# One layer step with a mixture of experts: register loads placed ahead of a wait, the order of gathers and adds, a table sum moved in part to GpSimd, and idle products

**Profile.** The page is one execution under the profiler, slowest core; times in us unless marked ns, Lnnn a source line. Parts: engine busy times, 40 slices in busy tenths (PEclk is TensorE's granted clock), DMA queues, the critical chain, the costliest instruction groups (busy, mean ns, idle before and its releaser), DMA issues. The chain is left out here.

```text
span 2781.2 us, 48997 instructions
## 1 busy us (share of the span) xinstructions
PE 2620.3 (94%) x16668; PEld 1450.8 (52%) x16669; DVE 1369.1 (49%) x2153; ACT 929.7 (33%) x1404; POOL 730.1 (26%) x860
## 2 busy tenths in 40 slices
PE   7997999998999899999999979899999999999988
PEld 4564888874666656666666646533333333233334
DVE  3333332333757587872211147356666655556644
ACT  3213333333424210001100022155555555555541
POOL 1000211210534100000000001355555555555530
PEclk8998999999989999999999989999999999999998
DMA  6530100011011111211210423299888998999946
GB/s 249 214 121 15 27 16 16 16 54 49 24 31 46 32 35 29 70 35 35 97 34 16 172 90 117 96 315 312 291 280 286 348 338 279 341 309 355 319 109 247
DMA packets 161847, 407.77 MB, mean 147 GB/s; under 512 B 19139, under 2 KB 106255, under 8 KB 133433
## 3 DMA queue, kind: packets, MB, share of 16 engines
q1 hardware_dynamic: 135521, 336.95, 33.0%
q0 software_dynamic: 26208, 69.27, 10.4%
HBM read 343.19 MB, written 75.95 MB: 151 GB/s over the span
## 5 line engine op out<-in xcount | busy, mean ns | idle before, releaser
L2694 PE MATMUL ps<-big 128*32 x1248 | 551.9, 595 | 2.4 <-DVE big L2873 1.6
L2695 PE MATMUL ps<-xT,big 128*32 128x512 f32 x1248 | 551.9, 595 | 0.0
L2616 POOL DMA_INDIRECT big<-u_rows,big x312 | 324.4, 1040 | 139.4 <-issue 71.3
L1760 PE MATMUL ps<-big 128*128 128x352 f32 x1152 | 346.7, 461 | 5.7 <-SPq L1696 5.7
L2788 ACT ACTIVATE xT<-big 128x1024 f32 x312 | 311.0, 1047 | 0.0
L2694 PEld LDWEIGHTS ps<-big 128*32 128x32 f32 x1248 | 136.7, 110 | 332.3 <-issue 332.1
L1760 PEld LDWEIGHTS ps<-big 128*128 128x128 f32 x1152 | 219.7, 191 | 129.1 <-SPq L1696 6.1
L2711 PE MATMUL ps<-big 128*32 x624 | 282.2, 595 | 3.2 <-DVE xT L2889 3.2
L2712 PE MATMUL ps<-xT,big 128*32 128x512 f32 x624 | 282.2, 595 | 0.0
L849 PE MATMUL ps<-big 128*128 128x352 f32 x576 | 205.6, 463 | 2.1 <-DMA big<-in_w_in 2.0
L1304 PE MATMUL ps<-big 128*128 128x352 f32 x576 | 185.2, 469 | 10.2 <-DVE big L1524 7.6
(11 more groups left out here) (621 smaller groups left out, 5038.5 us busy)
## 6 DMA issues: line engine op xcount, KB each, us to landing
big<-in_exp_w_gate SPq DMA_DIRECT2D x64, 1024.0 KB, 6.8
big<-in_exp_w_up SPq DMA_DIRECT2D x64, 1024.0 KB, 9.4
big<-in_exp_w_down SPq DMA_DIRECT2D x64, 1024.0 KB, 10.4
big<-in_ada_w SPq DMA_DIRECT2D x24, 1024.0 KB, 7.8
big<-in_w_in SPq DMA_DIRECT2D x48, 512.0 KB, 4.0
x_keep<-xT SPq DMA_DIRECT2D x2, 4224.0 KB, 16.1
y_rows<-pick SPq DMA_DIRECT2D x16, 512.0 KB, 14.3
big<-y_rows SPq DMA_DIRECT2D x16, 512.0 KB, 12.6
```

The lines of the kernel that those rows point to most:

```text
L1760: ins = pe.matmul(ps[:, c, 0:CW], ring_g[:, q % 2, j, :], k.hT[:, j, c * CW:(c + 1) * CW], start=(j == 0), stop=(j == KT - 1))
L2616: g.indirect_dma_start(out=x_rows[:, u, x * 256:(x + 1) * 256], out_offset=None, in_=u_quarters, in_offset=bass.IndirectOffsetOnAxis(idx_i ...
L2694: pe.matmul(out[0:QUAD], xT[:, u, j, 0:QUAD], gate_up[:, j], **edges)
L2695: pe.matmul(out[QUAD:HALF], xT[:, u, j, QUAD:HALF], third_up[unit][:, :, cols], **edges)
```

**Old kernel.**

| what | value |
|---|---|
| median of 3 runs | 2782.24 us (2778.79 to 2784.44) |
| profiled execution: its own time, its span | 2782.99 us, 2781.2 us |
| TensorE busy over the span, mean granted clock | 94%, 0.97 |
| 1807 to 2700 us: TensorE busy | 852.85 of 893 us, clock 1.00 |
| 1807 to 2700 us: VectorE, ScalarE, GpSimd busy | 539.79, 478.58, 499.72 us |
| 1807 to 2700 us: share of the DMA engines, rate | 0.90, 302 GB/s |
| 2704 to 2782 us: TensorE busy, clock | 62.69 of 78 us, 0.87 |
| 2717 to 2745 us / 2745 to 2760 us: share of the DMA engines | 1.03 / 0.36 |
| behind the gap before 655.3 us: six products of 128x352 | 3.61 us |
| from 660.9 us on: 32 products of 128x352 | 9.73 us |

**Reference program.**

```python
def moe(u, ...):                    # u [T, D]
    # sigmoid routing, top-k experts of each token, their weights gw
    buf_t, buf_w = ...              # each block's 128 rows: token and weight
    xb = u_pad[buf_t].reshape(NB, 128, D)
    yb = lax.map(expert_block, (xb, block_e)).reshape(NB * 128, D) * buf_w[:, None]
    routed = jnp.zeros_like(u_pad).at[buf_t].add(yb)[:T]
    return routed + swiglu(u, sh_w_gate, sh_w_up, sh_w_down)

x = x + gt2 * moe(...)              # gate, residual
y = rmsnorm(x, final_norm_w)        # the output
```

**Change tried.** There are four parts.

1. VectorE's step calls `turn_x(n + 1)` behind its register loads and ahead of `hidden(n)`, where it called `turn_x(n + 2)` at its end. The order of the transposes among the other work stays; the register loads now stand ahead of the transpose and its wait.
2. GpSimd's prologue gathers one block more, and in the loop it gathers block n + 4 ahead of the add of block n, where it was block n + 3.
3. In the finish GpSimd adds the first two tables, and TensorE sums the third with that result: four identity products of a tile in place of six.
4. TensorE does products whose result nobody reads, in five places: 5 at the end of `setup`, 6 at the end of `delta_project`, 6 at the end of `delta_rule`, 5 at the end of `gla_rule`, behind its loop over chunks, 9 in `project_out` ahead of the router's products.

```diff
+def keep_array_busy(k, pe, bank, count):
+
+    moving = k.pair[:, 0:4, :].rearrange("p a b -> p (a b)")
+    for _ in range(count):
+        pe.matmul(k.ps[:, bank, :], k.ident[:, :], moving, start=True, stop=True)
@@ setup
             turn_mod(k, pe, 2).then_inc(mod_turned, 1)
+            pe.wait_ge(consts_done, 1)
+            keep_array_busy(k, pe, 4, 5)
@@ delta_project
             ins.then_inc(sums_turned, 1)
+            pe.wait_ge(mod_added, 2)
+            keep_array_busy(k, pe, 6, 6)
@@
-            add_mod(k, v, 2, 6, st)
+            add_mod(k, v, 2, 6, st).then_inc(mod_added, 1)
@@ delta_rule
                     pe.transpose(ps[:, 2, 0:P], osr, k.ident[:, :]).then_inc(ot_filled, 1)
+            pe.wait_ge(fill_drained, fed[0] // KT)
+            keep_array_busy(k, pe, F0, 6)
@@ gla_rule
                 fill(points[i, "end"])
+            keep_array_busy(k, pe, 0, 5)
@@ project_out
             pe.wait_ge(drained, KT)
+            keep_array_busy(k, pe, 1, 9)
             pe.wait_ge(sampled, 1)
@@ experts, GpSimd
-                for n in range(first, first + NX + 1):
+                for n in range(first, first + NX + 2):
                     gather(n, n % NX)
-                for n in range(first, first + NX - 1):
-                    gather(n + NX + 1, (n + 1) % NX)
-                    add(n, n % 2)
                 loops = (last - first) // NX
                 with g.Fori(1, loops - 1) as j:
                     for r in range(NX):
                         gather(j * NX + (first + NX + r), (first + r) % NX)
-                        add(j * NX + (first - 1 + r), (1 + r) % 2)
+                        add(j * NX + (first - NX + r), r % 2)
                 for n in range(first + loops * NX, last):
                     gather(n, n % NX)
-                    add(n - NX - 1, (n - 1) % 2)
-                for n in range(last - NX - 1, last):
+                    add(n - NX - 2, n % 2)
+                for n in range(last - NX - 2, last):
                     add(n, n % 2)
@@ experts, VectorE
                 def step(n, u, x, times, y=True, turn=True):
                     newest, offs = newest_of(v, n), down_offsets_of(v, n)
                     newest_up, off_up = newest_of(v, n + 1), column_of(v, n + 1, 0, (NW - 1) * SLOT)
+                    if turn:
+                        turn_x(n + 1, 1 - u, x, times)
                     hidden(n, u)
                     copies_up(n + 1, newest_up, off_up)
                     if y:
                         copy_y(n - 1, 1 - u)
                     copies_down(n, newest, offs)
-                    if turn:
-                        turn_x(n + 2, u, x, times)
...
@@ finish
 def finish_gpsimd(k, f, g):
     g.sem_inc(f.all_added, 1)
+    for t in range(NT):
+        r = f.rows[0:tokens_of(t), t, :]
+        g.wait_ge(f.loaded[t], 48)
+        g.tensor_tensor(r, r, f.second[0:tokens_of(t), t, :], ALU.add).then_inc(f.pool_summed, 1)
@@
-        for half in range(2):
-            cols = slice(half * 512, half * 512 + 512)
-            for i, part in enumerate((f.rows[:, t, :], f.second[:, t, :], f.third[t])):
-                ins = pe.matmul(ps[0:n, banks_of(t) + half, :], k.ident[0:n, 0:n], part[0:n, cols], start=(i == 0), stop=(i == 2))
+        for i, part in enumerate((f.third[t], f.rows[:, t, :])):
+            if i:
+                pe.wait_ge(f.pool_summed, t + 1)
+            for half in range(2):
+                cols = slice(half * 512, half * 512 + 512)
+                ins = pe.matmul(ps[0:n, banks_of(t) + half, :], k.ident[0:n, 0:n], part[0:n, cols], start=(i == 0), stop=(i == 1))
```

More of the change, by code:

```diff
@@ L2907, in step @@
                     copies_down(n, newest, offs)
-                    if turn:
-                        turn_x(n + 2, u, x, times)
                 def fixed(n, **what):
-                    step(n, (n - first) % 2, (n + 2) % NX, (n + 2) // NX, **what)
+                    step(n, (n - first) % 2, (n + 1) % NX, (n + 1) // NX, **what)
                 loops = (last - first - 4) // NX
-                fixed(first, y=False)
+                fixed(first, y=False, turn=False)
                 fixed(first + 1)
@@ L2918, in run @@
                         n = first + 2 + r
-                        step(j * NX + n, r % 2, (n + 2) % NX, j + (n + 2) // NX)
-                for n in range(first + 2 + loops * NX, last - 2):
+                        step(j * NX + n, r % 2, (n + 1) % NX, j + (n + 1) // NX)
+                for n in range(first + 2 + loops * NX, last - 1):
                     fixed(n)
-                fixed(last - 2, turn=False)
                 newest, offs = newest_of(v, last - 1), down_offsets_of(v, last - 1)
@@ L2948, in __init__ @@
         (self.all_added, self.gate_spread, self.norm_spread, self.spread_turned, self.rows_ready, self.gated, self.turned, self.summed,
-         self.filled, self.scaled, self.rooted, self.finished, self.eps_ready, self.dstep) = (
+         self.filled, self.pool_summed, self.scaled, self.rooted, self.finished, self.eps_ready, self.dstep) = (
             k.sem("fi_" + x) for x in ("all_added", "gate_spread", "norm_spread", "spread_turned", "rows_ready", "gated", "turned",
-                                       "summed", "filled", "scaled", "rooted", "finished", "eps_ready", "dve_step"))
+                                       "summed", "filled", "pool_summed", "scaled", "rooted", "finished", "eps_ready", "dve_step"))
 def finish_sync(k, f, sp):
```

**Estimate beforehand.** The prediction took TensorE to be the limit in the expert loop, with only its 33.4 us wait for VectorE's hidden product open to the change. It summed 2782 - 18 - 11 - 4 = 2749 us, range 2728 to 2768.

**Effect.** Change in run time: -1.3%.

The changed kernel takes 2744.57 us (median of 4 runs, 2743.76 to 2747.52) against 2780.55 us before: a ratio of 0.9872, 95% interval 0.9859 to 0.9885; the medians differ by 36.0 us. The forecast was 2749 us, range 2728 to 2768.

What follows compares the result with a forecast made beforehand.

Steps and rivals of the forecast that it cites:

- forecast 18: Expert loop: loads moved ahead of the wait and gathers sent one block earlier win 18 us.
- half of the 33.4 us: Expert loop: half of TensorE's wait for VectorE's hidden product is won, since DMA engines are 90% busy there.
- The theory that the register loads were the main part: Expert loop, experiments' theory: loads between VectorE's transpose and hidden product make TensorE wait; moving them alone wins 14 to 19 us.
- the chain of adds stays: Expert loop: the chain of adds remains, a reason to count only half of the 33.4 us wait.
- way to a slower kernel: Expert loop: adds behind one more gather stop TensorE 0.5 us in each of 78 blocks, about 2800 us; slower 0.04.
- forecast 11: Finish: one table less for TensorE wins 11 us, limited by loads until about 2745 and the third store's buffer.
- forecast 4.3: Finish: a tile takes about 4.3 us of TensorE's work in place of 6.0, with one table of three less.
- forecast 2.5: Finish: GpSimd's add of a tile takes about 2.5 us and fits beside TensorE's work.
- nine tiles' 15 us: Finish: nine tiles would give 15 us if late loads and the third store's buffer did not limit it.
- The idle products (forecast 4: Gaps after which TensorE's clock was low: filling them with idle products wins 4 us in all.
- 1 to 2 us in each place: Gaps such as those of 10.6 and 7.6 us: each filled place saves 1 to 2 us.

**Why the prediction was right in its sum, and where a term of it was off.**

**The main cause of the 36 us.** Three parts make it up, each measured alone: the loop's two reorderings 15.8 us, the finish 10.1 us, the idle products 9.8 us; together 35.7 of the 36.0 us (by the ratios 15.9, 12.0 and 8.6 us, each good to some 3 to 5 us). The largest is the loop: with both reorderings TensorE's wait for VectorE's hidden product went from 33 to 2.5 us, and the loop from 891.6 to 872.0 us in the trace. The forecast gave these parts 18, 11 and 4 us and named the same mechanisms. Its sum of 33 us fell within 3 us partly by luck: two terms were too large by 2.2 and 0.9 us, and the third too small by 5.8 us.

**The loop (forecast 18, measured 15.8).** TensorE was the limit, and the forecast held that only its wait for VectorE could be won. It took half of the 33.4 us of that wait; half is 16.7 us, and 18 stands in the sum. What it left open was which half of the change does it. The register loads moved alone won 4.7 us: VectorE's wait for gathered rows grew from 121 to 274 us and took up the time of the loads, because rows that are sent for late land late whatever VectorE does before. The gathers one block further ahead of the adds, alone, won 11.4 us: a gather goes out one add earlier. These two sizes are loose (by the intervals of the ratios 1 to 9 us and 9 to 20 us), and in the one trace of each the loop was shorter by the same 9 us. What is clear is that neither half alone removes TensorE's wait (28 and 15 us stay of 33), and both do. The theory that the register loads were the main part was wrong.

**Why only about half of the wait was won.** The forecast said that the chain of adds stays. It does, but the half that was lost is not a rest of the old wait: that wait is gone (2.3 us), and another stands in its place. In the changed kernel VectorE and ScalarE wait 95 and 84 us for adds to land, which they hardly did before, and ScalarE's weight copies come late to TensorE for 19.9 us. TensorE's idle time in the loop fell by 13.3 us (40.2 to 26.9); that the loop was 19.4 us shorter in the trace comes from another 6.2 us in which its products took less time, which the forecast had no term for. With a scatter that stores in place of adding, so that the sum over experts is left out, the loop fell by another 27 us to 845 us, of which TensorE is busy 838. The forecast had this same chain as its way to a slower kernel, 0.5 us in each of 78 blocks. Those 39 us, with the finish's 11 taken off, make about 2810 us, where it said 2800. The stops came, but about 0.26 us a block (19.9 / 78), and smaller than what they replaced. The Trainium skill, DMA: Bandwidth & Descriptors, Rules for kernel authors, says that an accumulating DMA reads its destination and writes it later, so that another's write in between is lost, and to wait for the earlier one's semaphore. No run here shows such a loss; adds that don't wait for each other weren't tried for that reason.

**The finish (forecast 11, measured 10.1).** The steps held: a tile went from 6.02 to 4.31 us when TensorE summed two tables and not three (forecast 4.3), GpSimd's addition took 2.36 us beside it (forecast 2.5), and the gain stayed under nine tiles' 15 us because VectorE waited 5.15 us for an output buffer whose store was issued behind all the loads. Two tiles behind that wait came 3.78 us apart, so a part of it was made good.

**The idle products (forecast 4, measured 9.8).** This is the term that was mis-sized. It was priced as 1 to 2 us in each place; there are five places, which makes 5 to 10 us, and the sum took 4. The price fits the gap that the trace shows best. Before the change TensorE had nothing to do from 647.7 to 655.3 us; the granted clock from 648 to 656 us was 0.50, the lower of TensorE's two levels (1.2 GHz, the other is 2.4), and the six products of 128x352 behind the gap took 3.61 us. With the gap filled they ran at a granted clock of 1.00 and took 2.33 us. The Trainium skill, TensorE: Matmul & The Clock Gate, Loop structure matters more than you think, has matmuls behind a long wait run cold; by that the products behind each gap are the ones that gain, and the trace agrees with 2.33 for 3.61 us.

The gain is not one short group behind each gap, though. With these products alone, by the times at which the parts begin, the stretch up to `delta_rule` became 2.7 us shorter, `delta_rule` itself, which has idle products right ahead of it, not at all, `gla_rule` 2.3 us, `conformer_and_merge` 1.8 us, `project_out` 0.4 us and `route` 2.8 us. The 1.3 us of the six products are about half of `gla_rule`'s gain. In `route`, which has no idle products of its own, the mean granted clock was 0.94 in place of 0.91. This last gain is not a fixed one: in the kernel with the plain scatter, with the same idle products, `route` ran at 0.91 and won 0.1 us, and the loop began 7.8 us earlier than before the change and not 10. No run takes the five places apart, so what each is worth, and why `delta_rule` won nothing, stays open.

**What to carry to other kernels.**

When an engine is late, ask which of its inputs is late before moving its own work: work hidden behind a wait wins less than its length if the awaited data is itself sent for late, and the trace then shows much of the same idle time under another name. On a queue that serves two chains in order (gathers and adds here), put the one that feeds the critical engine ahead of the one that waits for its own predecessor, and expect the other chain to become the next limit. Each part of a change run alone shows which term of a sum was priced wrong. When small gains are split by stage from traces, look first at how far a stage with unchanged code differs from one trace to the next: here up to 6 us.

**What the runs showed of the hardware.**

- An accumulating scatter of 128 rows of 4 KB cost more than a plain one: 1.98 against 1.03 us of GpSimd (medians), 91% against 83% of the DMA engines over the loop, and 27 us of the loop in all. The queue of the gathers and scatters took 10.5% against 6.8% of the DMA engines' time for the same 69.3 MB.
- GpSimd added two 128x1024 float32 tiles in 2.34 to 2.37 us while VectorE's products of the same shape kept their 1.22 to 1.28 us.
- Register loads cost less idle time behind VectorE's copies than behind its transpose: 1.5 us a block ahead of the transpose where nothing else was waited for (112.0 us in 76 blocks, with the plain scatter), against 3.1 us a block between the transpose and the hidden product before the change (168.9 us in 55 blocks). In the trace they run partly while the copies ahead of them are still being made.
- The two halves of the loop's change alone scatter more from run to run (2767 to 2784 us in ten runs, and 2757 to 2777 us in six) than both together (2765.0 to 2768.7 us in five); no run looks into why.
